# Moving the instants at which two engines split weights, in a two-layer mixer kernel

## The edit

It does four things. The staged start takes two `fm` jobs instead of three, and the three small products for the bias rows stand behind the second instead of the third job, with the orders of ScalarE and VectorE made to fit. In the last group of `tm` jobs ScalarE splits weights 12 and 13 one tile later, and takes its square roots and logarithms (`forget_logs`) one tile later, behind tiles 1 and 3 instead of 0 and 2. In the attention VectorE makes the low part of a weight in the same step in which ScalarE makes its high part, where it was one step later; the same for the first weights of the gates (`gate_splits`). Weights 16 and 17 get their high parts one step later, in the first step of kind A.

```diff
-                if l == 0 and i == 2:
+                if l == 0 and i == 1:
                     bias_jobs = [job(...) for i in range(3)]
...
-            for n, i in ((c0 + 2, 14), (c0 + 3, 15), (a0 - 1, 16), (a0 - 1, 17), (a0 + 2, 18), ...
+            for n, i in ((c0 + 2, 14), (c0 + 3, 15), (a0, 16), (a0, 17), (a0 + 2, 18), ...
                 splits_at.setdefault(n, []).append(ly["w"][i])
... TensorE
-                    staged_lin(ly["fm"][0:3], ly["xu"])
+                    staged_lin(ly["fm"][0:2], ly["xu"])
                     if l == 0:
                         bias_rows()
-                    for j in ly["fm"][3:]:
+                    for j in ly["fm"][2:]:
                         split_lin(j)
... ScalarE
-                        for ld in ly["w"][0:3]:
+                        for ld in ly["w"][0:2]:
                             high_weights(ld)
                     else:
-                        high_weights(ly["w"][2])
                         root(ly["norm"])
                         act.wait_ge(S["h_stored"], 64)
                     high_tiles(ly["xu"])
+                    high_weights(ly["w"][2])
...
-                        if l == 0 and i in (2, 3, 5):
-                            (bias_rows, start_exp, start_lambda)[(i - 1) // 2]()
+                        if l == 0 and i in (1, 3, 5):
+                            (bias_rows, start_exp, start_lambda)[i // 2]()
...
-                        if t in (1, 2):
-                            high_weights(ly["w"][11 + t])
-                        if t in (0, 2):
-                            forget_logs(l, t == 2)
+                        if t in (2, 3):
+                            high_weights(ly["w"][10 + t])
+                        if t in (1, 3):
+                            forget_logs(l, t == 3)
... VectorE, attention: end of step n
-                    for ld in splits_at.get(n - 1, ()) if first < n <= end else ():
+                    for ld in splits_at.get(n, ()) if n < end else ():
                         low_weights(ld)
-                    if ly and n > split_from[ly["l"]]:
+                    if ly and n >= split_from[ly["l"]]:
                         for i in range(2 + ly["l"]):
-                            gate_splits(ly, (n - 1 - split_from[ly["l"]]) * (2 + ly["l"]) + i)
+                            gate_splits(ly, (n - split_from[ly["l"]]) * (2 + ly["l"]) + i)
... VectorE, start and first projections
-                low_weights(w[6])
+                for ld in w[5:7]:
+                    low_weights(ld)
...
-                    for ld in ly["w"][2 * l:3]:
-                        low_weights(ld)
+                    if l == 0:
+                        for ld in ly["w"][0:2]:
+                            low_weights(ld)
                     low_tiles(ly["xu"])
-                    for ld in ly["w"][3:6 - l]:
+                    for ld in ly["w"][2:5]:
                         low_weights(ld)
```

More of the change, by code:

```diff
@@ L788, in build @@
                 places_of = [c0 + i for i in range(8)] + [a0] + [a0 + i for i in range(8)] + [b0 + i for i in range(6)]
-            for n, i in ((c0 + 2, 14), (c0 + 3, 15), (a0 - 1, 16), (a0 - 1, 17), (a0 + 2, 18), (a0 + 3, 19), (b0, 20), (b0 + 1, 21)):
+            for n, i in ((c0 + 2, 14), (c0 + 3, 15), (a0, 16), (a0, 17), (a0 + 2, 18), (a0 + 3, 19), (b0, 20), (b0 + 1, 21)):
                 splits_at.setdefault(n, []).append(ly["w"][i])
```

## What the kernel has to compute

```python
for l in range(DEPTH):                       # 2 layers, 528 tokens, width 1024
    u = rms_norm(h, ln_mix[l])
    (aq, ak, av, bq, bk, bv, cq, ck, cv, dq, dzf, dzb, di, dg, gz) = split_in(u @ w_in[l])
    y_a = windowed_sink_attention(aq, ak, av, attn_sink[l], bias_a)
    y_b = axial_rope_attention(rms_norm(bq), rms_norm(bk), bv, row, col, key_ok)
    y_c = differential_attention(cq, ck, cv, lam, bias_c, key_ok, diff_subnorm[l], lam_init)
    y_d = hgrn2_bidirectional(dq, dzf, dzb, di, dg, lb_all[0, l], lb_all[1, l], valid, hgrn_out_norm[l])
    merged = sum over n of gate[:, :, n] * (y_n @ w_branch[l, n])
    h = h + merged @ w_out[l]
    h = h + (silu(u2 @ w_ffn_gate[l]) * (u2 @ w_ffn_up[l])) @ w_ffn_down[l]
return second_block(rms_norm(h, ln_final)[:, META_END:], ...)
```

## Where the time went without the edit

| | before |
|---|---|
| time, median of 3 (lowest to highest) | 3288.58 us (3285.46 to 3288.67) |
| profiled execution, its own time | 3285.46 us |
| span of that execution | 3283.3 us |
| granted TensorE clock, mean | 0.964 |
| TensorE matmul busy | 3071.5 us (94%) |
| VectorE busy | 1770.3 us (54%) |
| ScalarE busy | 1004.3 us (31%) |
| chain that ended last, by engine | PE 84%, DVE 9%, ACT 5%, issue 2% |

### One profiled run, no edit

How to read it: one execution, slowest core, us unless ns; L and a number is a source line. 1 busy time by engine, 2 the same in 40 slices (tenths; PEclk the granted TensorE clock), 3 DMA queues, 4 the chain that set the end, 5 groups by cost and what they waited for, 6 DMA issues and landing times.

```text
span 3283.3 us, 51814 instructions
## 1 busy us (share of the span) xinstructions
PE 3071.5 (94%) x21724; PEld 2595.2 (79%) x21724; DVE 1770.3 (54%) x3315; ACT 1004.3 (31%) x1728; POOL 218.5 (7%) x455
## 2 busy tenths in 40 slices
PE   8989999999999899999999999989999797789997
PEld 7767888999999887788898788858888454568886
DVE  4563576457656436457655756556356434553334
ACT  4655222232212246522223222233222114332121
POOL 0130112000000101121100000000000000000000
PEclk8989999999999999999999999989999898999999
DMA  5200111234433320111113444412334210213231
GB/s 175 97 27 33 57 57 50 71 130 161 161 116 126 125 78 27 46 43 64 57 65 136 167 160 139 139 56 91 111 119 168 90 40 2 76 59 104 88 104 70
DMA packets 74494, 302.47 MB, mean 92 GB/s; under 512 B 10728, under 2 KB 11112, under 8 KB 69272
## 3 DMA queue, kind: packets, MB, share of 16 engines
q1 hardware_dynamic: 57880, 230.04, 20.5%
q0 software_dynamic: 16384, 69.13, 5.8%
HBM read 288.51 MB, written 14.63 MB: 92 GB/s over the span
## 4 chain that ended last, share of the span: by engine, by line
PE 84%; DVE 9%; ACT 5%; issue 2%; DMA 0%; POOL 0%; DVEq 0%; ACTq 0%; SPq 0%
PE acc L1040 18%; PE acc L1041 17%; PE acc L1042 17%; PE acc L1302 5%; PE acc L1303 5%; PE acc L1304 5%; PE acc L1074 3%; PE acc L1345 2%; ACT temps L1679 2%; PE acc L1205 1%; DVE work L1975 1%; PE acc L1059 1%; PE acc L1179 1%; DVE normed L1993 1%; PE acc L1366 1%
## 5 line engine op out<-in xcount | busy, mean ns | idle before, releaser
L1041 PE MATMUL acc<-normed_r,toep_r 128*128 128x512 f32 (+1 forms) x1824 | 643.9, 353 | 0.0
L1608 ACT ACTIVATE toep_r<-ring 128x1024 fp32r<-128x1024 f32 (+2 forms) x340 | 392.7, 1157 | 709.9 <-PE acc L1042 709.1
L2026 DVE TENSOR_TENSOR ring_r<-ring,toep_r 128x1024 fp32r<-128x1024 f32 (+2 forms) x340 | 458.0, 1348 | 263.4 <-ACT toep_r L1608 263.2
L1041 PEld LDWEIGHTS acc<-normed_r,toep_r 128*128 128x128 f32 x1824 | 345.4, 189 | 46.3 <-issue 0.2
L1040 PE MATMUL acc<-work_r,toep_r 128*128 128x512 f32 (+1 forms) x1024 | 354.0, 346 | 6.5 <-DVE temps_r L2017 6.3
L1042 PE MATMUL acc<-work_r,ring_r 128*128 128x512 f32 (+1 forms) x1024 | 353.0, 345 | 0.0
L1040 PE MATMUL acc<-mixed_r,toep_r 128*128 128x264 f32 (+1 forms) x1056 | 344.0, 326 | 5.1 <-DVE ring_r L2026 4.4
L1042 PE MATMUL acc<-mixed_r,ring_r 128*128 128x264 f32 (+1 forms) x1056 | 340.0, 322 | 0.0
L1040 PE MATMUL acc<-temps_r,toep_r 128*128 128x512 f32 x768 | 304.5, 397 | 24.6 <-DVE normed_r L2012 15.2
L1302 PE MATMUL acc<-residual_r,toep_r 128*128 128x264 f32 (+1 forms) x1024 | 315.4, 308 | 1.6 <-DVE mixed L2213 1.6
L1041 PE MATMUL acc<-work_r,toep_r 128*128 128x512 f32 (+1 forms) x880 | 307.3, 349 | 0.0
(11 more groups left out here) (389 smaller groups left out, 5374.7 us busy)
## 6 DMA issues: line engine op xcount, KB each, us to landing
ring<-in_w_pair SPq DMA_DIRECT2D x176, 512.0 KB, 3.5
ring<-in_w_down SPq DMA_DIRECT2D x64, 704.0 KB, 4.1
ring<-in_w_gb SPq DMA_DIRECT2D x64, 640.0 KB, 3.9
extra<-in_w_ada POOLq DMA_DIRECT2D x18, 1024.0 KB, 6.0
toep<-in_w_ada POOLq DMA_DIRECT2D x18, 1024.0 KB, 5.7
ring<-in_w_tm SPq DMA_DIRECT2D x24, 512.0 KB, 4.5
ring<-in_w_out SPq DMA_DIRECT2D x24, 512.0 KB, 3.5
ring<-in_w_fm SPq DMA_DIRECT2D x20, 512.0 KB, 3.8
```

The lines of the kernel that those rows point to most:

```text
L1041: mm(out, wh, xl[:, a:z], start=False, stop=False)
L1608: A(high(ld), slot(ld), ACT.Copy).then_inc(S["w_high"], 1)
L2026: V.tensor_tensor(low(ld), slot(ld), high(ld), ALU.subtract).then_inc(S["w_low"], 1)
```

## On the chip

Run time went up by 1.3%.

| | before | after |
|---|---|---|
| time, median of 4 (lowest to highest) | 3288.11 us (3285.46 to 3288.67) | 3329.39 us (3328.59 to 3332.18) |
| ratio after / before | | 1.0129, 95% interval 1.0111 to 1.0146 |
| profiled execution, its own time | 3285.46 us | 3336.33 us |
| span of that execution | 3283.3 us | 3334.2 us |
| granted TensorE clock, mean | 0.964 | 0.955 |

The account below looks back on a forecast made before the run. TensorE was taken to set most of the chain of waits, with kind C bound by the VectorE-ScalarE exchange. Losses of 10 + 5 + 2 less 0.5 gave 16.5 us, so 3305 us, between 3296 and 3311.

Parts of the forecast that it names:

- kind A: Attention steps where weights 16 and 17 are split later while later low splits leave the chain: 1 us a layer, 2 us lost.
- kind C: Attention steps bound by the VectorE-ScalarE exchange: VectorE waits for ScalarE's high part, losing 2.9 and 2.1 us, 10 in both layers.
- kind B: Attention steps where VectorE was said to wait mostly for TensorE, so no loss was counted.
- The credit for low splits that leave later steps: In kind A, later low splits leave the chain; counted within the net loss of about 1 us a layer.
- The first projections: Before attention: later logarithms at the end of the token-major jobs lose 5 us; the staged start gains 0.5 at most.
- The other side: Fills, ring slots and gates' first pieces start earlier, TensorE's pauses shrink more than VectorE loses: near 3282 us; faster 0.07.

## Looking back

### Why the prediction was wrong

The main cause of the 41 us: in the attention VectorE was made to split the low part of a weight in the same step in which ScalarE splits its high part, and that high part is the last thing ScalarE does in a step. With the high parts moved one step ahead again and the low parts left where the change put them, the kernel took 3291.63 us instead of 3329.39; before it was 3288.11. The prediction named this mechanism and the direction, but counted it for kind C and hardly elsewhere. It said 3305 us, between 3296 and 3311. Between like events of the two traces, kind C grew by 6.4 us in layer 0 and 6.8 in layer 1, kind A by 1.7 and 5.5, kind B by 13.8 and 7.8.

- **Kind B was counted as nothing: the step that failed.** It holds over half of the 42 us by which the attention grew. The prediction argued that VectorE waits there mostly for TensorE, so that a delay would vanish in that slack. The slack is real (3.29 us before the scores of one step) but smaller than the new delay, which is the wait and the split together: 3.08 + 1.22 us for weight 20, 5.83 + 1.23 us for weight 21, and 3.76 + 2.89 us for the first two gate weights. For weight 20 the 4.30 us exceed the slack by 1.0, and the next exponentials slip by 0.9. At the gates the scores were ready some 3.5 us before VectorE took them up. Moving the gates' first weights and tiles alone cost 16 us (3303.58 us), and the sum of the prediction had no term for it.
- **Kind A was put at 2 us and was too small.** The starts of the exponentials in the two traces slip by 1.6 us within kind A of layer 0 and by 5.5 us within that of layer 1, against 1 us a layer. Before the low parts of weights 16 and 17 VectorE now waits 1.76 us in layer 0 and 7.77 in layer 1. The credit for low splits that leave later steps did not come: behind the step that one left, the slip grows by 0.1 and 0.3 us. What layer 0 gains back, 2.5 us of slip, it gains at a step at whose head VectorE had waited 2.33 us for a copy of ScalarE's before the change; the like wait in layer 1 was 0.43 us.
- **Kind C had the right mechanism, a little too small.** Predicted were 2.9 and 2.1 us a layer; the exponentials slip by 2.8 and 2.9 us in layer 0, and by 0.7 us more in the steps behind. The second is longer because the sum used the time at which ScalarE's high part ended before. After the change ScalarE's copy of a fill waited 0.58 us for TensorE, and the high part came 0.9 us later in its step. Moving the low parts of weights 14 to 21 alone, in kinds C, A and B, cost 27 us (3315.07 us).
- **The first projections were right in size, in part by luck.** Predicted were 5 us lost to the later logarithms and 0.5 gained at the start; the traces show 2.3 and 1.7 us lost in the two layers. With the attention put back and only that part of the change left, the median was 3.5 us up, in an interval that just holds no change. TensorE waits 2.9 us for ScalarE's last copy instead of 0.5 us, in each layer: the table load and five logarithms (1.28 + 2.71 us) that stand in front of that copy begin 1.5 us later. But in layer 0 TensorE starts on the attention only 1.1 us later (116.22 instead of 115.12 us), and most of the rest is the first scores, 2.09 instead of 1.14 us at the lower clock, which the sum did not have.
- **The other side did not come.** With every low part as early as in the change and the wait taken away, the kernel took 3291.63 us, no less than the 3291.42 us with the whole attention as before and the first projections changed: no gain from earlier low parts shows. The stretch behind the attention of layer 0 took 811.65 us before and 811.70 after.

A second effect makes the delays dearer, and the prediction left it out: TensorE pauses, and its granted clock falls. In the attention of layer 0 the mean granted clock went from 0.95 to 0.89, and nearly as many matmuls (1708 and 1706 recorded) kept TensorE busy for 191.9 us instead of 180.5. So 11.4 of the 21.9 us in that stretch are longer busy time and 10.5 are more idle time; in layer 1 it is 6.4 and 13.7 of 20.1 us. What either would have cost without the other was not measured; with the wait removed both went together. The Trainium skill, "TensorE: Matmul & The Clock Gate", Part 1, says that a hardware gate lets the array run at 1.2 instead of 2.4 GHz by how busy it has been. The trace agrees: behind the 2.05 us for which TensorE stood still at the gates' first weights, the granted clock is 0.50 from 321 to 326 us, and in the like steps before the change it stayed at 1.00.

For the logarithms, the Trainium skill, "ScalarE: Activation LUTs", "What ACT_TABLE_LOAD costs", gives about 1.28 us for a table load and 1.38 us more for a drain. The trace agrees with the load (1.28 us) and shows no drain on either side of it: the operation ahead ends at 111.88 us, the load starts at 111.90 and the first logarithm at 113.19.

The three parts of the change, each alone, add up to 46 us, the whole to 41. The intervals of the parts (for the two of the attention some 6 us to either side) are too wide to say whether they overlap.

### What to carry to other kernels

When two engines hand work to each other in a software pipeline, a consumer put at the end of the step of its producer waits for all that the producer does in that step, and its own work then comes on top; here one step between the two made the hand-off free (3291.63 instead of 3329.39 us). So leave one step between producer and consumer, as long as the buffers allow it. Such a delay is to be held against the slack of every stage that it enters as wait plus work, not as the work alone; "mostly waits for the other engine" is no number: here a slack of 3.29 us met 3.08 + 1.22 us. And when producer and consumer are both moved, count each place where the pair appears: here 12 weights and tiles per layer, not only those in the stage that looked tightest.

### What was not expected of the hardware

Delays on VectorE and ScalarE came back as longer work on TensorE, at a lower granted clock: in the last steps of the attention of layer 0 TensorE's mean clock was 0.96 before and 0.75 after, and 213 and 212 matmuls there kept it busy for 18.0 and 22.6 us. The windows view of before, with the columns as above:

```profile
295.00:318.35 23.35, 18.02 (x213) 12.43 (x213) 12.22 (x36) 15.10 (x39) 0.00 (x0) 0.96 0.04 16
```

The same view of after:

```profile
311.10:342.50 31.40, 22.57 (x212) 14.31 (x209) 12.14 (x35) 15.32 (x38) 0.00 (x0) 0.75 0.04 14
```

Within it, after the change, TensorE was busy for 2.40 us in the first 5 us shown, at 0.93, and the granted clock was 0.50 and 0.51 in the two stretches behind:

```profile
316.00:321.00 5.00, 2.40 (x32) 1.72 (x28) 4.47 (x8) 2.02 (x3) 0.00 (x0) 0.93 0.00 0
321.00:326.00 5.00, 3.13 (x10) 0.98 (x10) 1.69 (x5) 3.73 (x10) 0.00 (x0) 0.50 0.00 0
326.00:334.00 8.00, 6.99 (x36) 3.82 (x36) 1.92 (x8) 3.00 (x7) 0.00 (x0) 0.51 0.01 2
```
